# Half of the gate multiplies of PEER routing moved from ScalarE to GpSimd

## The chip, the cores and the metric

The kernel runs on one core of a Trainium2 chip. The metric is the device time of one execution in microseconds (us). The engines are named as the profile names them: PE (TensorE), DVE (VectorE), ACT (ScalarE), POOL (GpSimd) and SP (SyncE, which here only issues transfers).

## The reference, cut to what matters

Two decoder layers are run for 512 prompt tokens and 64 sample tokens. Each layer ends in a PEER block: every token picks, for each of 8 heads, 16 of 128 x 128 experts with a softmax gate, so 128 experts and 128 gates per token.

```python
tv, ti = lax.top_k(cand, PK_TOPK)
eidx = jnp.take_along_axis(cidx, ti, axis=-1).reshape(TB, PK_HEADS * PK_TOPK)
gate = jax.nn.softmax(tv, axis=-1).reshape(TB, PK_HEADS * PK_TOPK)
act = jax.nn.gelu(jnp.einsum('td,tjd->tj', xb, u_tab[eidx]).astype(jnp.float32), approximate=False)
return jnp.einsum('tj,tjd->td', (gate * act).astype(xb.dtype), v_tab[eidx])
```

## The kernel before, in words

For 384 of the tokens the kernel does not gather experts. It builds, per token, a dense 128 x 128 table of gates (expert row by expert column) and stores it in DRAM (`g_scratch`), from where the next stage reads it. Building that table is the routing stage that the change touches. It runs once in each layer.

A token's table is a product of two one-hot matrices: A holds, for each of its 128 chosen experts, a one at the expert's row index, and B the gate at its column index; PE multiplies them. Eight tokens make an octet; 16 octets make a block of 128 tokens; three blocks make the stage (48 octets, `NOCT`). For an octet `o`:

- DVE compares `iota` with the routed indices and writes A and B of eight tokens at once, 128 x 2048 (`onehots`, L1899). There are four buffers (`ABs`, `NAB = 4`), so octet `o` waits until PE is through with octet `o - 4` (`g_done`).
- ACT multiplies each of the eight B tiles, 128 x 128, in place by the token's gate, a column of `routeT` (`gated`, L1863), eight instructions.
- PE makes eight products into two PSUM banks (L1842). Two pairs of banks take turns, so it waits for the eviction of octet `o - 2` (`g_out`).
- ACT evicts the two banks (`evicted`, L1872) into the staging tile that SP stores (L1990).

ACT's order in a block is written out by hand: `gated(m)`, then `evicted(m - 1)`, and at the block's end `evicted` of the last octet, then `routes_out` (L1857), which copies the next block's transposed routes out of PSUM. DVE starts the octets of block n only after `routes_out(n)` (semaphore `t_out`). Between the octets of blocks 0 and 1, DVE also works out the routes of the next block (compare L1961, multiply L1966, reduce L1970) and the routes of 64 late tokens (`late`). Block 2 has hardly anything besides the octets. POOL has no instruction in this stage. It works in other stages: splitting weights (L330), masks (L1252) and indirect gathers.

What is called block 0, 1 and 2 below is the stretch in which DVE makes the one-hots of that block.

Of the kernel before, what the change touches and what calls it, by code (L numbers as in the profile page):

```python
# [24 lines left out]
ALU = mybir.AluOpType  # L25
# [3 lines left out]
P = 128  # L29
# [130 lines left out]
def bc(ap, axis, n):  # L160

    shape = list(ap.shape)
    shape.insert(axis, n)
    return ap.unsqueeze(axis).broadcast_to(shape)


def trunk(nc, t):

    ctx = ExitStack()
    with ctx:  # L170
# [25 lines left out]
        def C(name, i=None):  # L196
            o, n = CONST[name]
            return cst[:, o:o + n] if i is None else cst[:, o + i * 64:o + (i + 1) * 64]
# [58 lines left out]
        with stage(nc, "consts_in", "x_in", "steps", "rel_copied", "rel_mm", "rel_row", "rel_out", "rel_in", "own_ready") as (  # L257
# [3 lines left out]
            @block.sync  # L261
            def _(sp):
                sp.dma_start(relb, t["rel_bias"]).then_inc(consts_in, 16)
                sp.dma_start(onehot, t["buckets"]).then_inc(consts_in, 16)
                sp.dma_start(fut, t["future"]).then_inc(consts_in, 16)
                sp.dma_start(cst[:, :], t["consts"]).then_inc(consts_in, 16)
                sp.dma_start(x_sb[:, 0:4, :], t["x_prompt"].rearrange("(i p) d -> p i d", p=P)).then_inc(x_in, 16)
                sp.dma_start(x_sb[0:64, 4, :], t["x_sample"]).then_inc(x_in, 16)

                sp.wait_ge(rel_row, 2 * H)  # L270
                sp.dma_start(rd, r4.rearrange("p h n -> p (h n)")).then_inc(rel_out, 16)
                sp.wait_ge(rel_out, 16)
                for h in range(H):
                    sp.dma_start(bias_p[:, h, :], bass.AP(rd.tensor, h * RP + 127, [[H * RP - 1, P], [1, 512]])).then_inc(rel_in, 16)
                    for c in range(2):
                        r = h * 16 + c * 8
                        sp.dma_start(bias_s[r:r + 8, :], bass.AP(rd.tensor, h * RP + 255, [[H * RP - 1, 8], [1, PAST + NEW]])).then_inc(rel_in, 16)
                sp.wait_ge(rel_in, 12 * 16)
                sp.wait_ge(x_in, 32)
# [29 lines left out]
        with nc.Fori(0, DEPTH) as layer:  # L309
# [929 lines left out]
            with stage(nc, "em_ready", "p1_done", "p1_out", "tt_done", "t_ready") as (  # L1239
# [16 lines left out]
                def _(pe):  # L1256
                    for n in range(FIRST):
                        _, m, g = steps[n]
                        pe.wait_ge(em_ready, m + 1)
                        if n >= 2:  # L1260
                            pe.wait_ge(t_ready, 2 * (n - 1))
                        for x, c, j, p in per_head(g):
                            last = pe.matmul(ps[p, n % 2, x:x + CH], tm(Em[m])[p, c, j], C("id64")[p], start=True, stop=True)
                        last.then_inc(p1_done, 1)
# [382 lines left out]
            with stage(nc, "keys_in", "wq_in0", "wq_in1", "hi_ready", "lo_ready", "q_done", "q_out", "s_done", "s_out", "v_steps", "ranked") as (  # L1647
# [75 lines left out]
                def _(dve):  # L1723
# [59 lines left out]
            OCT = 8  # L1783
            NOCT = GTOK // OCT
# [6 lines left out]
            routeT = rest[:, 2688:3840].rearrange("p (k t) -> p k t", k=3)  # L1791
# [18 lines left out]
            NAB = 4  # L1810
            ABs = [a.rearrange("p (m t n) -> p m t n", m=2, t=OCT)
                   for a in (arena[:, 9728:11776], arena[:, 11776:13824], rest[:, 4096:6144], rest[:, 6144:8192])]
            gd = t["g_scratch"]
            with stage(nc, "v_steps", "shifted", "exp_done", "route_ready", "t_done", "t_out",
                       "onehots_ready", "b_ready", "g_done", "g_out", "g_saved0", "g_saved1",
                       "late_in", "late_shifted", "late_exp", "late_rows", "late_turned", "first_in") as (
                    block, v_steps, shifted, exp_done, route_ready, t_done, t_out,
                    onehots_ready, b_ready, g_done, g_out, g_saved0, g_saved1,
                    late_in, late_shifted, late_exp, late_rows, late_turned, first_in):
                g_saved = (g_saved0, g_saved1)  # L1820
                PER = P // OCT

                @block.tensor
                def _(pe):
                    def turn(n):
                        pe.wait_ge(route_ready, n + 1)
                        if n >= 1:
                            pe.wait_ge(t_out, n)
                        for k in range(3):
                            last = pe.transpose(ps[:, 0, k * P:(k + 1) * P], route[:, k, n], C("ident"))  # L1830
                        last.then_inc(t_done, 1)

                    pe.sem_inc(g_out, 4)
                    turn(0)
                    for n in range(3):
                        with pe.Fori(0, PER // NAB) as o4:
                            for s in range(NAB):
                                o = o4 * NAB + (n * PER + s)
                                pe.wait_ge(g_out, o * 2 + 2)
                                pe.wait_ge(b_ready, o + 1)  # L1840
                                for k in range(OCT):
                                    last = pe.matmul(ps[:, 4 + 2 * (s % 2) + k // 4, (k % 4) * P:(k % 4 + 1) * P], ABs[s][:, 0, k], ABs[s][:, 1, k],  # L1842
                                                     start=True, stop=True)
                                    if k % 4 == 3:
                                        last.then_inc(g_done, 1)
                        if n < 2:
                            turn(n + 1)
                    pe.wait_ge(late_rows, 1)
                    for p in (lower, upper):
                        last = pe.matmul(ps[p, 1, 0:SAMP], l_row[p, 0], C("id64")[p], start=True, stop=True, skip_group_check=True)  # L1850
                    last.then_inc(late_turned, 1)

                @block.scalar
                def _(act):
                    def routes_out(n):
                        act.wait_ge(t_done, n + 1)
                        act.copy(routeT[:, :, n * P:(n + 1) * P], ps[:, 0, 0:3 * P].rearrange("p (k t) -> p k t", k=3)).then_inc(t_out, 1)  # L1857

                    def gated(o):
                        act.wait_ge(onehots_ready, o + 1)  # L1860
                        for k in range(OCT):
                            b = ABs[o % NAB][:, 1, k]
                            last = act.mul(b, b, routeT[:, 2, o * OCT + k:o * OCT + k + 1])  # L1863
                        last.then_inc(b_ready, 1)

                    def evicted(o):
                        for v in (2 * o, 2 * o + 1):
                            g, q = v // (TG // 4), v % (TG // 4)
                            if q == 0:
                                act.wait_ge(g_saved[g % 2], g // 2 * 16 + 16)  # L1870
                            act.wait_ge(g_done, v + 1)
                            act.copy(stg[:, g % 2, :, q * 4:q * 4 + 4], ps[:, 4 + q % 4, :].rearrange("p (t e) -> p e t", t=4)).then_inc(g_out, 1)  # L1872

                    for sg in range(2):
                        act.sem_inc(g_saved[sg], 16)
                    act.wait_ge(shifted, 1)
                    act.activation(ex, ex, ACT.Exp).then_inc(exp_done, 1)
                    routes_out(0)
                    for n in range(3):
                        for m in range(PER):  # L1880
                            gated(n * PER + m)
                            if m:
                                evicted(n * PER + m - 1)
                        evicted(n * PER + PER - 1)
                        if n < 2:
                            routes_out(n + 1)
                        if n == 1:
                            act.wait_ge(late_shifted, 1)
                            act.activation(l_ex, l_ex, ACT.Exp).then_inc(late_exp, 1)
# [647 lines left out]
```

## Time and profile before

| | |
|---|---|
| median of 3 runs | 5017.39 us (5013.69 to 5023.82) |
| time of the profiled execution | 5016.14 us |
| its span in the trace | 5014.3 us |
| busy: PE, DVE, ACT, POOL | 4091.1, 2958.1, 1601.4, 1225.9 us |
| routing stage, first layer | about 1102 to 1309 us of the span |
| routing stage, second layer | about 3592 to 3799 us of the span |

The profiled execution took 1.84 us more than its span, which lies outside the first and last instruction. The busy time is an average over stages with different limits; what the stage at hand is bound by is read in the stage.

### The profile page before, as it was taken

Reading aid. Unit: us, or ns where it says so; the run is one execution under the profiler, and the core shown is the slowest. Engines: PE = TensorE matmul, PEld = TensorE weight load, DVE = VectorE, ACT = ScalarE, POOL = GpSimd, SP = SyncE. Lnnn points to the kernel's source line nnn. Section 1 sums busy time; section 2 is a strip of 40 time slices with the busy share of each in tenths; the row PEclk is TensorE's granted clock in tenths of the full one; section 3 lists DMA queues with packets and bytes.
Section 4 is the critical chain, followed back from the end, with each engine's and each line's share of the span. In section 5 each row is a group of like instructions: output and inputs, shape, how many; then the busy total and the mean of one; then the engine's idle time right before and its main releaser. Section 6 shows DMA issues by size and latency. Waiting matters only on the chain. (4 is left out here: it accounts for less than half of the span.)

```text
span 5014.3 us, 78540 instructions
## 1 busy us (share of the span) xinstructions
PE 4091.1 (82%) x30622; PEld 3544.5 (71%) x30622; DVE 2958.1 (59%) x5464; ACT 1601.4 (32%) x2972; POOL 1225.9 (24%) x856
## 2 busy tenths in 40 slices
PE   6956384856799999999979654948567999999998
PEld 5945383755699888877779444847456998888776
DVE  2064635498688766644420646355986887666444
ACT  2131211228633333322221312112285333333222
POOL 2300021210025544423322001112000255443332
PEclk9976686878999999999989667779789999999999
DMA  3211001202569999978721200012025799998786
GB/s 108 66 50 40 2 12 44 70 10 122 191 218 356 365 337 336 328 255 314 267 76 58 68 15 2 11 44 79 10 126 195 252 363 351 338 340 306 271 313 247
DMA packets 362024, 871.83 MB, mean 174 GB/s; under 512 B 25728, under 2 KB 180160, under 8 KB 357792
## 3 DMA queue, kind: packets, MB, share of 16 engines
q1 hardware_dynamic: 250848, 464.67, 27.3%
q0 software_dynamic: 110592, 402.70, 21.3%
q8 instruction: 152, 2.49, 0.2%
q10 hardware_dynamic: 320, 1.05, 0.1%
q14 instruction: 112, 0.92, 0.1%
HBM read 805.56 MB, written 61.58 MB: 173 GB/s over the span
## 5 line engine op out<-in xcount | busy, mean ns | idle before, releaser
L2214 PE MATMUL ps<-w_split,c_split 128*128 128x512 f32 x4608 | 1105.8, 393 | 0.0
L154 PE MATMUL ps<-x_split,w_split 128*128 128x384 f32 (+1 forms) x3104 | 1017.6, 328 | 79.8 <-PEq L130 49.9
L2214 PEld LDWEIGHTS ps<-w_split,c_split 128*128 128x128 f32 x4608 | 855.1, 188 | 251.4 <-issue 82.2
L156 PE MATMUL ps<-x_split,w_split 128*128 128x384 f32 (+1 forms) x3104 | 1002.1, 323 | 0.0
L155 PE MATMUL ps<-x_split,w_split 128*128 128x384 f32 (+1 forms) x3104 | 1001.2, 323 | 0.0
L154 PEld LDWEIGHTS ps<-x_split,w_split 128*128 128x128 f32 x3104 | 586.8, 189 | 176.1 <-issue 91.5
L155 PEld LDWEIGHTS ps<-x_split,w_split 128*128 128x128 f32 x3104 | 587.0, 189 | 5.4
L156 PEld LDWEIGHTS ps<-x_split,w_split 128*128 128x128 f32 x3104 | 586.6, 189 | 0.0
L2302 DVE CUSTOM_DVE_ANT_0 arena<-arena 128x1024 f32<-128x1024 f32 x384 | 467.9, 1220 | 47.4 <-DMA arena<-pk_u_rows,arena 26.9
L2129 ACT CAST w_split<-arena 128x1024 fp32r<-128x1024 f32 x256 | 268.7, 1050 | 644.0 <-PE ps L2214 643.7
L2176 POOL DMA_INDIRECT arena<-pk_u_rows,rows_sb x256 | 334.1, 1305 | 483.9 <-DVE arena L2302 468.3
L2286 DVE TENSOR_TENSOR w_split<-arena,w_split 128x1024 fp32r<-128x1024 f32 x256 | 313.1, 1223 | 209.0 <-ACT w_split L2129 207.9
L2176 POOL DMA_INDIRECT arena<-pk_u_rows,arena x128 | 174.1, 1360 | 954.4 <-POOLq L130 548.6
L2187 POOL DMA_INDIRECT arena<-pk_v,rows_sb x256 | 259.0, 1012 | 496.5 <-PE ps L2225 433.2
L330 POOL TENSOR_TENSOR w_split<-arena,w_split 128x2048 fp32r<-128x2048 f32 (+1 forms) x54 | 246.6, 4571 | 528.5 <-ACT w_split L324 528.5
L1842 PE MATMUL ps<-arena 128*128 128x128 f32 x1536 | 226.6, 310 | 148.7 <-ACT arena L1863 148.5
L2135 ACT ACTIVATE arena<-ps 128x384 f32<-128x384 f32 x256 | 125.8, 492 | 642.3 <-PE ps L156 642.3
L2282 DVE TENSOR_TENSOR w_split<-arena,w_split 128x1024 fp32r<-128x1024 f32 x256 | 312.4, 1220 | 25.5 <-ACT w_split L2123 25.5
L1842 PEld LDWEIGHTS ps<-arena 128*128 128x128 f32 x1536 | 209.8, 220 | 166.1 <-ACT arena L1863 166.1
L154 PE MATMUL ps<-w_split,x_split 128*128 128x256 f32 x800 | 228.4, 286 | 113.8 <-POOL w_split L330 113.8
L2370 DVE TENSOR_TENSOR x_sb<-x_sb,ps 128x512 f32<-128x512 f32 x192 | 131.3, 684 | 293.6 <-PE ps L2225 293.5
L2123 ACT CAST w_split<-arena 128x1024 fp32r<-128x1024 f32 x256 | 267.7, 1046 | 32.1 <-SPq L2106 17.7
(432 smaller groups left out, 5974.3 us busy)
## 6 DMA issues: line engine op xcount, KB each, us to landing
arena<-pk_u SPq DMA_DIRECT2D x256, 512.0 KB, 7.3
arena<-pk_v SPq DMA_DIRECT2D x256, 512.0 KB, 6.3
g_scratch<-arena SPq DMA_DIRECT2D x24, 2048.0 KB, 6.3
arena<-w_in SPq DMA_DIRECT2D x28, 1024.0 KB, 5.4
arena<-g_scratch SPq DMA_DIRECT2D x32, 768.0 KB, 11.5
x_split<-g_scratch SPq DMA_DIRECT2D x32, 768.0 KB, 11.5
arena<-pk_wq SPq DMA_DIRECT2D x16, 1024.0 KB, 6.2
arena<-cache_k SPq DMA_DIRECT2D x32, 256.0 KB, 2.7
```

Of the source, the lines that this page charges most:

```text
L154: pe.matmul(out, lhi, rhi, start=(n == 0), stop=False)
L155: pe.matmul(out, lhi, rlo, start=False, stop=False)
L156: last = pe.matmul(out, llo, rhi, start=False, stop=(n == len(terms) - 1))
L1842: last = pe.matmul(ps[:, 4 + 2 * (s % 2) + k // 4, (k % 4) * P:(k % 4 + 1) * P], ABs[s][:, 0, k], ABs[s][:, 1, k], start=True, stop=True)
L2123: act.copy(us[:, s, 0], u_raw[:, s]).then_inc(u_hi, 1)
L2129: act.copy(vs[:, s, 0], v_raw[:, s]).then_inc(v_hi, 1)
L2176: pool.indirect_dma_start(u_got[:, n % RING], None, u_rows, bass.IndirectOffsetOnAxis(ap=rowid[i][:, j:j + 1], axis=0)).then_inc(f_u[n % R ...
L2187: pool.indirect_dma_start(v_got[q % 2][:, g], None, v_rows, bass.IndirectOffsetOnAxis(ap=rowid_t[LATE if q < QUADS[0] else 0][:, tok:tok + ...
L2214: done = pe.matmul(ps[:, 1 + 2 * j + n, :], c_of[hc], vs[:, s, hv, n * 512:(n + 1) * 512], start=first and m == 0, stop=last and m == 2, s ...
L2282: dve.tensor_tensor(us[:, s, 1], u_raw[:, s], us[:, s, 0].bitcast(F32), ALU.subtract).then_inc(u_ready, 1)
L2286: dve.tensor_tensor(vs[:, s, 1], v_raw[:, s], vs[:, s, 0].bitcast(F32), ALU.subtract).then_inc(v_ready, 1)
L2302: dve.tensor_tensor_reduce(out=u_got[:, n % RING], in0=u_got[:, n % RING], in1=near_x[i], scale=1.0, scalar=0.0, op0=ALU.mult, op1=ALU.add ...
```

## The change

Octets with an odd number are no longer gated by ACT. POOL multiplies them: one TENSOR_TENSOR of 128 x 1024 in place of eight ACT instructions, with the gates broadcast along the columns. POOL waits for the same semaphore (`onehots_ready`) as ACT did. PE waits for odd octets on a new semaphore, `b_ready_odd`, and counts both by pairs. Evictions stay on ACT, all of them. DVE's and SP's programs stay as they are.

```diff
@@ PE @@
                                 pe.wait_ge(g_out, o * 2 + 2)
-                                pe.wait_ge(b_ready, o + 1)
+                                pe.wait_ge(b_ready_odd if s % 2 else b_ready, o4 * (NAB // 2) + (n * PER // 2 + s // 2 + 1))
@@ POOL @@
+                @block.gpsimd
+                def _(pool):
+                    for o in range(1, NOCT, 2):
+                        pool.wait_ge(onehots_ready, o + 1)
+                        b = ABs[o % NAB][:, 1]
+                        pool.tensor_tensor(b, b, bc(routeT[:, 2, o * OCT:(o + 1) * OCT], 2, P), ALU.mult).then_inc(b_ready_odd, 1)
@@ ACT @@
                     def gated(o):
+                        if o % 2:
+                            return
                         act.wait_ge(onehots_ready, o + 1)
```

ACT's instructions at the start of block 0, before the change (L1857 copies the routes, L1863 gates, L1872 evicts):

```order
L1857 COPY arena<-ps 128x3x128
L1863 ACTIVATE arena<-arena 128x128 x16
L1872 COPY arena<-ps 128x128x4 x2
L1863 ACTIVATE arena<-arena 128x128 x8
L1872 COPY arena<-ps 128x128x4 x2
L1863 ACTIVATE arena<-arena 128x128 x8
```

The same place after it (L1864 copies the routes, L1872 gates, L1881 evicts):

```order
L1864 COPY arena<-ps 128x3x128
L1872 ACTIVATE arena<-arena 128x128 x8
L1881 COPY arena<-ps 128x128x4 x2
L1872 ACTIVATE arena<-arena 128x128 x8
L1881 COPY arena<-ps 128x128x4 x4
L1872 ACTIVATE arena<-arena 128x128 x8
```

Where ACT gated one octet and evicted one in turn, it now gates one and then evicts two: the last of the pair before and the even one that it has just gated.

POOL's instructions from the last weight split before the stage (L330) on, after the change; L1858 is the new multiply, and L126 and L129 belong to the hand-over between stages:

```order
L330 TENSOR_TENSOR w_split<-arena,w_split 128x2048 x6
L126 UNCONDITIONAL_BRANCH
L129 ISA x11
L1853 UNCONDITIONAL_BRANCH
L1858 TENSOR_TENSOR arena<-arena 128x1024 x24
L126 UNCONDITIONAL_BRANCH
```

POOL had nothing between the weight split and the gathers of the next stage, and now has 24 multiplies there.

## Rows read from the trace of the kernel before

**Rows 1.** Busy time by engine in blocks 0, 1 and 2, first layer.
```profile
1120.80:1186.70 65.90, 38.51 (x259) 35.68 (x259) 59.30 (x63) 53.95 (x161) 0.00 (x0) 0.84 0.23 96
1186.70:1251.70 65.00, 39.36 (x259) 36.44 (x259) 56.24 (x30) 54.00 (x162) 0.00 (x0) 0.84 0.31 129
1251.70:1308.80 57.10, 35.01 (x260) 32.09 (x260) 37.07 (x21) 53.23 (x162) 0.00 (x0) 0.94 0.45 184
```
**Rows 2.** DVE in order of time: start, length, instruction, idle before; both layers.
```profile
1175.49 4.50 DVE L1899 TENSOR_TENSOR arena<-cst,arena 128x2048 f32<-128x2048 f32 x2
...
1186.77 2.29 DVE L1961 TENSOR_TENSOR arena<-cst,arena 128x2048 f32<-128x2048 f32 x1 [6.18 <-ACT arena L1857]
...
1238.77 4.49 DVE L1899 TENSOR_TENSOR arena<-cst,arena 128x2048 f32<-128x2048 f32 x2
1251.74 13.30 DVE L1899 TENSOR_TENSOR arena<-cst,arena 128x2048 f32<-128x2048 f32 x6 [8.48 <-ACT arena L1857]
...
1265.78 2.29 DVE L1899 TENSOR_TENSOR arena<-cst,arena 128x2048 f32<-128x2048 f32 x1
...
3677.03 2.29 DVE L1961 TENSOR_TENSOR arena<-cst,arena 128x2048 f32<-128x2048 f32 x1 [6.64 <-ACT arena L1857]
...
3742.09 11.10 DVE L1899 TENSOR_TENSOR arena<-cst,arena 128x2048 f32<-128x2048 f32 x5 [8.57 <-ACT arena L1857]
```
**Rows 3.** The one-hot line of DVE: length in ns, least, median and most.
```profile
L1899 DVE TENSOR_TENSOR arena<-cst,arena x48: 2281/2285/2294, 1123.0 to 1295.1; 128x2048 f32<-128x2048 f32 x48
```
**Rows 4.** ACT in order of time: end of block 0, and block 2.
```profile
1181.11 2.45 ACT L1863 ACTIVATE arena<-arena 128x128 f32<-128x128 f32 x8
1183.46 1.05 ACT L1872 COPY arena<-ps 128x512 f32<-128x512 f32 x2
...
1185.70 0.59 ACT L1872 COPY arena<-ps 128x512 f32<-128x512 f32 x1 [0.31 <-PE ps L1842]
1186.18 0.48 ACT L1857 COPY arena<-ps 128x384 f32<-128x384 f32 x1
...
1254.07 4.78 ACT L1863 ACTIVATE arena<-arena 128x128 f32<-128x128 f32 x16 [2.20 <-DVE arena L1899]
...
1308.32 0.59 ACT L1872 COPY arena<-ps 128x512 f32<-128x512 f32 x1 [0.31 <-PE ps L1842]
```
**Rows 5.** PE in order of time: the last octet of block 0.
```profile
1183.61 2.05 PE L1842 MATMUL ps<-arena 128*128 128x128 f32 x16 [1.24 <-ACT arena L1863]
```
**Rows 6.** SP's transfers in order of time: the last stores, the next stage's first load.
```profile
1297.26 12.02 SPq L1990 DMA_DIRECT2D g_scratch<-arena  x2
1317.07 0.62 SPq L2087 DMA_DIRECT2D arena<-g_scratch  x1
```
**Rows 7.** POOL's two-input line at 1024 elements: busy us, mean ns.
```profile
L330 POOL TENSOR_TENSOR w_split<-arena,w_split 128x1024 fp32r<-128x1024 f32 x2 | 4.8, 2397 | 14.5 <-ACT w_split L324 14.5
```
**Rows 8.** Two DVE lines elsewhere: length in ns, least, median and most.
```profile
L1748 DVE TENSOR_TENSOR arena<-arena x16: 939/940/5295, 975.3 to 3581.7; 128x768 f32<-128x768 f32 x16
L386 DVE TENSOR_SCALAR arena<-x_sb,small x20: 745/750/5035, 39.3 to 3413.1; 128x1024 f32<-128x1024 f32 x20
```
**Rows 9.** DVE in order of time, where POOL multiplies (last row: where it doesn't).
```profile
41.27 9.94 DVE L386 TENSOR_SCALAR arena<-x_sb,small 128x1024 f32<-128x1024 f32 x2
...
961.45 0.68 DVE L1733 MAX8 arena<-arena 128x8 f32<-128x128 f32 x3
...
1023.69 5.29 DVE L1748 TENSOR_TENSOR arena<-arena 128x768 f32<-128x768 f32 x1
...
1089.97 0.68 DVE L1733 MAX8 arena<-arena 128x8 f32<-128x128 f32 x3
```
**Rows 10.** POOL in order of time at the same places.
```profile
40.82 4.94 POOL L330 TENSOR_TENSOR w_split<-arena,w_split 128x2048 fp32r<-128x2048 f32 x1 [10.56 <-ACT w_split L324]
...
961.07 4.60 POOL L330 TENSOR_TENSOR w_split<-arena,w_split 128x2048 fp32r<-128x2048 f32 x1 [28.77 <-ACT w_split L324]
...
1023.58 4.59 POOL L330 TENSOR_TENSOR w_split<-arena,w_split 128x2048 fp32r<-128x2048 f32 x1 [10.62 <-ACT w_split L324]
```

More of the change, by code:

```diff
@@ L1815, in trunk @@
                        "onehots_ready", "b_ready", "g_done", "g_out", "g_saved0", "g_saved1",
-                       "late_in", "late_shifted", "late_exp", "late_rows", "late_turned", "first_in") as (
+                       "late_in", "late_shifted", "late_exp", "late_rows", "late_turned", "first_in", "b_ready_odd") as (
                     block, v_steps, shifted, exp_done, route_ready, t_done, t_out,
                     onehots_ready, b_ready, g_done, g_out, g_saved0, g_saved1,
-                    late_in, late_shifted, late_exp, late_rows, late_turned, first_in):
+                    late_in, late_shifted, late_exp, late_rows, late_turned, first_in, b_ready_odd):
                 g_saved = (g_saved0, g_saved1)
```

## The prediction

> **What bounds the kernel now.** The chain that ended last covers only a quarter of the span and doesn't reach the routing stage, so I read the stage itself: first the busy time by engine in its three blocks, then DVE, ACT and PE in order of time. In blocks 0 and 1, DVE is busy for 59.30 of 65.90 us and 56.24 of 65.00 us; in block 2 only for 37.07 of 57.10, while ACT has 53.23 [rows 1]. So two blocks are DVE's and the third is ACT's. What DVE lacks to a full block is one wait at its end: the last one-hots of block 0 end at 1179.99 and the next block starts at 1186.77, 6.78 later; in block 1 it is 1243.26 to 1251.74, 8.48 [rows 2]. In that tail ACT gates the last octet, PE multiplies it, and ACT evicts it and copies the routes [rows 4, 5]. The end of block 2 is the end of the stage: the last store is issued behind the last eviction, and the next stage's first load some 8 us after that [rows 6], so whatever the stage gains or loses goes into the total. The stage is run twice, and the rows of the second layer are like those of the first (its two tail waits are 0.46 and 0.09 us longer [rows 2]).
>
> **What the change does to ACT.** Gating an octet takes ACT 2.35 us (1181.11 to 1183.46), and half of that goes. What stays is a loop: gate an even octet, wait for PE's product of it, evict it, gate the next. From the end of gating to the end of the second eviction's turn it is 1183.46 to 1186.18, 2.72 us [rows 4]. So ACT could do a pair of octets in 2.35 + 2.72 = 5.07 us.
>
> **What POOL's multiply costs by itself.** The trace has no multiply with this operand pattern. The nearest row is a two-input POOL instruction of the same size, 2.40 us [rows 7]. I take that. One per pair of octets leaves POOL far from full.
>
> **What POOL's multiply does to DVE.** This is the term that decides. The one-hot compare reads two operands from SBUF and takes 2281 to 2294 ns each time in this stage, where POOL is silent [rows 3]. Elsewhere a DVE instruction of that kind, L1748, takes 0.94 us, but once 5.29 [rows 8]: it is the one at 1023.69, issued 0.11 us after a POOL multiply had begun at 1023.58, which ran for 4.59 [rows 9, 10]. DVE stood until POOL was through. At the start of the kernel DVE had instructions queued back to back (L386, 0.75 us alone [rows 8]) as POOL came in with two multiplies in a row. Two of the DVE instructions took 9.94 together, and POOL's first 4.94 where 4.60 is the length elsewhere [rows 9, 10]. So the two engines took turns: POOL waited for the DVE instruction under way, went ahead of the next, and DVE got one in before POOL's second. DVE lost about 5.03 - 0.75 = 4.28 us to a multiply of 4.60, some 0.3 less than its length; for L1748 it was 4.46 of 4.59. Instructions with one input go on: three MAX8 beside a POOL multiply take 0.68, as they do without one [rows 9].
> The one-hots stand back to back, so L386 is the nearest case: I take 2.40 - 0.3 = 2.1 us for each multiply that holds up DVE, with 2.0 and 2.3 as bounds. The Trainium skill ("SBUF — State Buffer", section "Who interferes with whom") says that a DVE instruction with two SBUF inputs contends with a POOL instruction that reads SBUF, and that the later of the two is blocked for the whole of the other. By that rule each costs the full 2.40, and the 17 or so per layer would make the total about 10 us longer than my sum; the rows show a little less than the whole.
>
> **The sum, block by block.** POOL's turn for an odd octet comes when its one-hot is done; by then DVE has begun its next instruction, so POOL goes in after that one.
> Block 0: behind octets 1, 3 and 5 stand two-input instructions of 2.2 us (L1961, L1966): three times 2.1. Behind octet 7 stand two reduces with one input, 4.4 us, which hide it. Behind octet 9 stand two short copies and then a two-input add: 1.9. Behind 11 and 13 the late tokens' MAX8 and searches, 4.3 us each, hide it. Together 8.2. Behind octet 15 DVE waits anyway. The tail is then POOL's 2.40, two hand-overs of about 0.15 together, and from PE's start to DVE's next block 1183.61 to 1186.77, 3.16 [rows 2, 5]: 5.7 in place of 6.78, so 1.1 is won. Block 0: +7.1.
> Block 1: octets 1, 3, 5 as before; 7 hidden; behind 9 and 11 stand two-input instructions (L1932, L1933), behind 13 a short one and then the next one-hot. Six times 2.1 = 12.6; the tail is 5.7 in place of 8.48, 2.8 won. Block 1: +9.8.
> Block 2: DVE's own work is 16 one-hots at 2.20 from start to start and 0.74 of small work between [rows 2], 36.0; seven multiplies go in before the last one-hot, 14.7. Then POOL 2.40 and 0.15, and from PE's start to the end of the last eviction 1183.61 to 1186.29, 2.68 [rows 4, 5]: 55.9. Before, it was 1251.74 to 1308.91, 57.2 [rows 2, 4]. Block 2: -1.3. A pair costs DVE and POOL 4.40 + 2.1 = 6.5 us, more than ACT's 5.07, so DVE sets the pace here too, and nearly all of ACT's gain is given back.
> First layer +15.6; second layer, with its slightly longer tails won back, +15.1. Against the profiled execution of 5016.14 that is 5046.8, so 5047. That execution lies 1.25 below the median of the three runs.
> At no cost: the new semaphore and PE's other wait (PE has 4.1 us of work in a pair of 6.5), and ACT's double evictions (while POOL and PE do the odd octet). The four buffers hold: PE is through with an octet more than a one-hot's time before DVE needs its buffer again. Were that cover gone, DVE would wait on `g_done`.
>
> **The rivals.**
> A, no turns between POOL and these compares (their second input is a small broadcast row, unlike L1748's): then only tails and ACT's rhythm count. Tails: -1.1 and -2.8. Block 2: from the first gating at 1254.07 seven pairs of 5.07, then 2.35, one PE octet of 2.05 and a last tail of 2.7, and some 1.7 for PE's slow first octet: 44.3 in place of 54.8 [rows 4, 5], -10.5. That gives -14.4 and -14.9 in the two layers: 4987. It decides if a one-hot next to a multiply stays at 2.29. L1748's row speaks against it. 0.07.
> B, turns, but DVE goes first whenever it has a next instruction, so POOL gets in only where DVE reads one input or waits for a buffer. Then DVE comes to a halt at every fourth octet in block 2, for POOL's 2.40 and PE's octet with its hand-overs, 4.65 in all, three times, and two multiplies wait for the end: +0.5. In blocks 0 and 1 the reduces and the late tokens' work hide more: about +4.3 and +7.0. Some +23 in both layers: 5039. L386, which was interrupted between queued instructions, speaks against it. 0.13.
> C, the reduces don't hide octet 7's multiply (no row shows a reduce beside POOL): 2.1 more in four blocks, 5055. By the Trainium skill (same section) a reduce never contends on this chip, and C falls away. 0.08.
> D, the multiply is so much slower with its broadcast operand that more is lost: at 2.7 us, 0.3 more at 17 places and three tails a layer, 5059. 0.05.
>
> **How the numbers follow.** My forecast has 0.67. A measurement of this kernel can tell about 0.2%, 10 us, from no change. The bounds of 2.0 and 2.3 for a hold-up move the forecast by -3 to +7; B lies at 5039, C at 5055 and D at 5059. The range of 5032 to 5060 holds the forecast, B, C and most of D, and leaves out A. Slower by over 0.2%: forecast, B, C and D, less a little of B, 0.90; within 0.2%: a weak form of B or of A, 0.04; faster: A, 0.06.
>
> **What would show it.** Right: of the one-hot line's 48 in a layer some 14 are near 4.3 us and the rest at 2.29; L1961, L1966 and the reduces keep their lengths; POOL's multiplies are 2.4 us long by the least, and up to 4.6 where they wait for DVE; ACT idles more, before its gating, on DVE; blocks 0, 1 and 2 take about 73, 75 and 56 us. Wrong: a one-hot line that stays at 2.29 (A); DVE idle on PE at every fourth octet (B); reduces of 4.4 us (C); a least POOL length well over 2.4 (D).

## The result, and the profile after

The changed kernel takes 5027.35 us (median of 9 runs), the kernel before 5014.6 (median of 9). The ratio is 1.0025, with a 95% interval from 1.0013 to 1.0036: slower, the way that was forecast, by 12.8 us where some 30 were forecast. The time lies 4.65 us under the low end of the range. One of the nine runs took 10372 us and has no part in the ratio.

The three blocks of the first layer in the changed kernel, by engine, answer to [rows 1]:

```profile
1118.60:1192.80 74.20, 43.40 (x259) 41.04 (x259) 67.78 (x63) 37.11 (x98) 21.13 (x8) 0.74 0.20 85
1192.80:1264.40 71.60, 41.67 (x259) 39.34 (x259) 66.13 (x31) 37.08 (x98) 22.94 (x8) 0.81 0.28 117
1264.40:1316.80 52.40, 35.14 (x260) 32.92 (x260) 47.79 (x21) 36.76 (x97) 27.05 (x8) 0.90 0.50 200
```

The columns are the stretch and its length, then busy time of PE, PE's weight loads, DVE, ACT and POOL, PE's granted clock as a share of the full one, and DMA. Block 0 grew by 8.3 us and block 1 by 6.6, block 2 shrank by 4.7; forecast were +7.1, +9.8 and -1.3. ACT lost a third of its busy time in each block, and DVE, to which nothing was added, is busy some 8 to 11 us longer in each.

DVE in order of time in the changed kernel (L1908 is the one-hots, L1970 the next block's route compare, L1979 its reduce, L1914 a copy for the late tokens):

```profile
1125.25 2.29 DVE L1970 TENSOR_TENSOR arena<-cst,arena 128x2048 f32<-128x2048 f32 x1
1127.45 6.19 DVE L1908 TENSOR_TENSOR arena<-cst,arena 128x2048 f32<-128x2048 f32 x2
...
1150.17 4.47 DVE L1979 TENSOR_REDUCE arena<-arena 128x128 f32<-128x2048 f32 x2
...
1159.20 1.90 DVE L1914 COPY arena<-arena 64x128 f32<-64x128 f32 x1
...
1180.09 4.49 DVE L1908 TENSOR_TENSOR arena<-cst,arena 128x2048 f32<-128x2048 f32 x2
...
1192.80 2.29 DVE L1970 TENSOR_TENSOR arena<-cst,arena 128x2048 f32<-128x2048 f32 x1 [5.92 <-ACT arena L1864]
...
1254.66 4.48 DVE L1908 TENSOR_TENSOR arena<-cst,arena 128x2048 f32<-128x2048 f32 x2
1264.37 16.70 DVE L1908 TENSOR_TENSOR arena<-cst,arena 128x2048 f32<-128x2048 f32 x6 [5.23 <-ACT arena L1864]
...
1283.16 28.91 DVE L1908 TENSOR_TENSOR arena<-cst,arena 128x2048 f32<-128x2048 f32 x10
```

POOL's multiplies at three of these places:

```profile
1125.41 3.88 POOL L1858 TENSOR_TENSOR arena<-arena 128x1024 f32<-128x1024 f32 x1 [83.77 <-DVE arena L1908]
...
1133.71 3.88 POOL L1858 TENSOR_TENSOR arena<-arena 128x1024 f32<-128x1024 f32 x1 [4.43 <-DVE arena L1908]
...
1150.33 1.90 POOL L1858 TENSOR_TENSOR arena<-arena 128x1024 f32<-128x1024 f32 x1 [4.43 <-DVE arena L1908]
```

And the two lines' lengths, least, median and most in ns:

```profile
L1858 POOL TENSOR_TENSOR arena<-arena x48: 1894/3344/3880, 1125.4 to 3810.7; 128x1024 f32<-128x1024 f32 x48
...
L1908 DVE TENSOR_TENSOR arena<-cst,arena x96: 2275/2285/3987, 1120.8 to 3806.7; 128x2048 f32<-128x2048 f32 x96
```

This is the taking of turns that was forecast. The multiply that is issued at 1125.41 finds DVE in the two-input L1970, waits for it, and is done at 1129.29; the one-hots behind take 6.19 for two in place of 4.49, so 1.70 is lost. The multiply at 1150.33 meets the reduces and takes 1.90, and the reduces take 4.47, as they did before. The ten one-hots at the end of block 2 take 28.91, where ten at 2.20 would take 22.1. Here only the size is off: alone, the multiply is 1.90 us long and not 2.40, and a hold-up 1.70 and not 2.1.

The tail of block 0 went the other way. It was to shrink from 6.78 to 5.7 us; it is 1184.58 to 1192.80, 8.2. PE's last two octets of the block and the clock in that stretch:

```profile
1184.91 6.79 PE L1842 MATMUL ps<-arena 128*128 128x128 f32 x32 [2.67 <-ACT arena L1872]
```
```profile
1184.90:1191.50 6.60, 6.59 (x32) 6.59 (x33) 1.95 (x2) 2.66 (x5) 1.68 (x1) 0.53 0.00 0
```

Two octets took 6.79 us, where one took 2.05 before [rows 5]: a granted clock of 0.53 is near the lower of the two levels, 1.2 GHz, and PE had stood 2.67 us before them, and 4.91 before the pair ahead of that. So the last even octet was not through when POOL was done with the odd one, and the odd one ran slowly too.

### The profile page after: what moved, and what is told of

Same layout as the page of the kernel before. It is cut to its first block and busy times, and to the rows that moved or that the text cites. A ratio compares the mean times of both kernels' runs of the same rounds, so it can differ in the third digit from the quotient of the medians.

```text
span 5029.0 us, 78206 instructions
## 1 busy us (share of the span) xinstructions
PE 4093.2 (81%) x30622; PEld 3554.5 (71%) x30622; DVE 3015.8 (60%) x5464; ACT 1499.6 (30%) x2588; POOL 1361.9 (27%) x904
## 5 line engine op out<-in xcount | busy, mean ns | idle before, releaser
L2138 ACT CAST w_split<-arena 128x1024 fp32r<-128x1024 f32 x256 | 268.7, 1050 | 649.1 <-PE ps L2223 648.7
L330 POOL TENSOR_TENSOR w_split<-arena,w_split 128x2048 fp32r<-128x2048 f32 (+1 forms) x54 | 246.5, 4570 | 531.3 <-ACT w_split L324 531.3
L1842 PE MATMUL ps<-arena 128*128 128x128 f32 x1536 | 238.5, 324 | 156.5 <-ACT arena L1872 129.9
L1842 PEld LDWEIGHTS ps<-arena 128*128 128x128 f32 x1536 | 225.0, 235 | 170.5 <-ACT arena L1872 138.7
L1252 POOL TENSOR_TENSOR arena<-arena,cst 128x1152 f32<-128x1152 f32 x24 | 63.3, 2650 | 810.3 <-SPq L126 754.2
## 6 DMA issues: line engine op xcount, KB each, us to landing
x_split<-g_scratch SPq DMA_DIRECT2D x32, 768.0 KB, 11.3
```

Of the source, the lines that this page charges most:

```text
L330: pool.tensor_tensor(w_part(s, 1)[:, :, 0:width], raw[:, s, :, 0:width], w_part(s, 0)[:, :, 0:width].bitcast(F32), ALU.subtract).then_inc( ...
L2138: act.copy(vs[:, s, 0], v_raw[:, s]).then_inc(v_hi, 1)
```

## The experiments

Eight kernels were run. The routing stage is taken from SP's first copy in it to the first load of the next stage; the rest of the span holds all other stages, which no kernel here alters.

| kernel | stage, layer 1 | layer 2 | rest of the span | time, median us | ratio to before [95%] |
|---|---|---|---|---|---|
| before | 214.94 | 215.50 | 4583.9 | | |
| changed | 225.14 | 225.12 | 4578.7 | 5027.35 | 1.0025 [1.0013, 1.0036] |
| e1, odd gates left out | 203.64 | 201.32 | 4577.8 | 4984.6 | 0.994 [0.9925, 0.9956] |
| e2, idle multiplies added | 229.89 | 231.46 | 4578.2 | 5045.93 | 1.0065 [1.0048, 1.0081] |
| e3, changed, iota in PSUM | 207.67 | 207.70 | 4583.7 | 5004.08 | 0.9985 [0.9971, 0.9999] |
| e4, before, iota in PSUM | 215.02 | 215.02 | 4576.9 | 5014.3 | 1.0001 [0.9989, 1.0013] |
| e5, multiplies behind the last product | 235.96 | 236.06 | 4584.9 | 5058.74 (one run) | |
| e6, POOL where free | 201.57 | 201.59 | 4584.9 | 4983.78 | 0.9932 [0.9917, 0.9947] |
| e7, PE kept busy | 225.02 | 225.10 | 4578.3 | 5030.18 (one run) | |
| e8, idle plain multiplies | 235.21 | 235.34 | 4582.0 | 5051.05 | 1.0067 [1.0049, 1.0085] |

Each ratio is against runs of the kernel before on the same chip (medians there: 5011.03 for e1 to e4, 5017.15 for e5 to e8); it need not be the quotient of the two medians, which lies inside the interval each time. The rest of the span differs by 8 us between profiles, without any change in it: that is how far a difference of the stages and one of the medians may lie apart.

**e1: ACT's relief alone.** The changed kernel without POOL.

```diff
-                @block.gpsimd
...
-                                pe.wait_ge(b_ready_odd if s % 2 else b_ready, ...)
+                                if s % 2:
+                                    pe.wait_ge(onehots_ready, o + 1)
+                                else:
+                                    pe.wait_ge(b_ready, ...)
```


> The changed kernel without GpSimd's multiplies: the gates of odd octets are left out, PE waits for their one-hots alone. Theory (GpSimd and the compares of VectorE take turns at reading SBUF, and that is what the change costs): the one-hot line stays at 2.29 us throughout, the tails shrink by 1.1 and 2.8 us, block 2 by some 10, so about 4987 us, ratio 0.994 to 0.996. Rival (the loss comes from PE, which stands longer between octets and falls to its lower clock, and from the longer chain behind each octet): the evictions come late here too, and the ratio is 0.998 to 1.001.

It measured 0.994. Its one-hots, as the grouped lines show them (count, busy us, mean ns, idle before):

```profile
L1904 DVE TENSOR_TENSOR arena<-cst,arena 128x2048 f32<-128x2048 f32 x96 | 215.1, 2285 | 17.8 <-ACT arena L1860 13.4 <-PE ps L1845 4.0
```

So ACT's relief is worth 30 us by the ratio and 25.5 by the two stages, near what rival A priced, and the changed kernel's loss hangs on POOL's multiplies. The tail of block 0 is longer here too in the first layer, 7.55 us of idle time where the kernel before has 6.18 [rows 2], at a clock of 0.61:

```profile
1183.04 2.29 DVE L1966 TENSOR_TENSOR arena<-cst,arena 128x2048 f32<-128x2048 f32 x1 [7.55 <-ACT arena L1860]
```
```profile
1175.20:1183.00 7.80, 7.04 (x35) 6.81 (x35) 0.26 (x2) 3.64 (x7) 0.00 (x0) 0.61 0.00 0
```

The second layer of the same execution doesn't have it. There PE stood as long before its last pair of octets and was granted its full clock; the pair took 3.84 us in place of 6.72, and DVE's wait is 4.67:

```profile
1175.22 6.72 PE L1845 MATMUL ps<-arena 128*128 128x128 f32 x32 [2.74 <-ACT arena L1868]
```
```profile
3653.38 3.84 PE L1845 MATMUL ps<-arena 128*128 128x128 f32 x32 [2.78 <-ACT arena L1868]
```
```profile
3653.30:3657.10 3.80, 3.72 (x33) 3.72 (x34) 0.32 (x2) 2.73 (x6) 0.00 (x0) 1.00 0.00 0
```

And e5's profile has the long tail in both layers, 8.1 and 8.2 us, though its stage up to PE's last product is that of the kernel before, but for one memset on POOL:

```profile
1188.14 2.29 DVE L1979 TENSOR_TENSOR arena<-cst,arena 128x2048 f32<-128x2048 f32 x1 [7.51 <-ACT arena L1875]
```
```profile
1180.30:1186.90 6.60, 6.54 (x33) 6.54 (x34) 0.30 (x2) 4.95 (x14) 0.00 (x0) 0.54 0.00 0
```

So PE's clock at this place differs between layers and between executions, with the change and without it. Whether the change makes the low clock likelier is not shown.

**e2: POOL's load alone.** The kernel before, with multiplies on memory that nobody reads.

```diff
+                @block.gpsimd
+                def _(pool):
...
+                    for o in range(1, NOCT, 2):
+                        pool.wait_ge(dummy, o // 2 + 1)
+                        pool.wait_ge(onehots_ready, o + 1)
+                        pool.tensor_tensor(d, d, bc(routeT[:, 2, o * OCT:(o + 1) * OCT], 2, P), ALU.mult).then_inc(dummy, 1)
```


> The kernel before, ScalarE gating all octets, with 24 multiplies of the same form added on GpSimd on memory that nobody reads; nothing waits for them. Theory: each holds up a two-input instruction of VectorE by 1.7 us, block 0 is longer by about 6.8 us, block 1 by about 8, block 2 not (ScalarE sets its pace), so +15 in each layer and a ratio of 1.005 to 1.007. Rival: nobody waits for GpSimd, so 1.000.

1.0065: nobody waits for these multiplies, and they cost 33 us by the ratio. The stage is 15.0 and 16.0 us longer, 31 in all. Two one-hots behind one of them:

```profile
1126.78 6.18 DVE L1909 TENSOR_TENSOR arena<-cst,arena 128x2048 f32<-128x2048 f32 x2
```

That is the changed kernel's row, without the change's chain. e1 and e2 together are the change taken apart. By the stage of the first layer it is -11.3 for ACT's relief and +15.0 for POOL's presence, together +3.7, against +10.2 measured for both. What is missing to the sum, 6.5, stands in block 2, from its first one-hot to the small cast behind it: 56.9 us before, 46.2 with ACT's relief alone, 56.6 with POOL's load alone, since ACT sets the pace there and covers it, and 52.2 with both. Apart they make -10.9, together -4.7, which is 6.2 us.

**e3 and e4: one operand of the compare out of SBUF.** The iota row is copied once per stage to a free PSUM bank, and the one-hots read it there; e3 on the changed kernel, e4, as a control, on the one before.

```diff
+                    st.did(dve.tensor_copy(ps[:, 2, 0:P], C("iota")))
...
-                            dve.tensor_tensor(ABs[o % NAB], bc(bc(C("iota"), 1, OCT), 1, 2), ...
+                            dve.tensor_tensor(ABs[o % NAB], bc(bc(ps[:, 2, 0:P], 1, OCT), 1, 2), ...
```


> The changed kernel with the iota row that the one-hots are compared with kept in PSUM, so that the compare has only one operand in SBUF. Theory: the one-hot line is 2.3 us at most throughout, GpSimd still waits behind the two-input route compares, the hold-ups are gone and the kernel is faster than the one before: ratio 0.994 to 0.997. Rival (chain and PE clock): as the changed kernel, 1.002 to 1.003.

> Control: the kernel before with the iota row in PSUM. Both: one-hots at 2.28 us, ratio 0.999 to 1.001. If reading PSUM is slower for this compare, the one-hot line shows it and the ratio goes over 1.001.

e4 is at 1.0001; the compare is as long from PSUM as from SBUF (2283 ns on average, first line; a median of 2285 before [rows 3]). In e3 it stays short beside POOL (second line):

```profile
L1899 DVE TENSOR_TENSOR arena<-ps,arena 128x2048 f32<-128x2048 f32 x96 | 215.8, 2283 | 34.9 <-PE ps L1842 17.5 <-ACT arena L1857 17.0
```
```profile
L1908 DVE TENSOR_TENSOR arena<-ps,arena 128x2048 f32<-128x2048 f32 x96 | 214.6, 2281 | 12.4 <-ACT arena L1864 10.4 <-PE ps L1842 1.6
```

So the mechanism holds for exactly the operand that was moved. The time, 0.9985, is faster than the changed kernel but short of the 0.994 to 0.997 that was expected: I had not counted the late tokens' instructions in DVE's program, which still read SBUF where POOL comes in:

```profile
1150.35 1.90 DVE L1914 COPY arena<-arena 64x128 f32<-64x128 f32 x1
...
1219.04 2.80 DVE L1942 TENSOR_TENSOR arena<-arena 128x1024 f32<-128x1024 f32 x1
...
1237.53 1.86 DVE L1946 TENSOR_SCALAR arena<-arena,cols_sb 128x64 f32<-128x64 f32 x1
```

Without POOL these take 0.22, 1.23 and 0.25. With a second L1942, they are 6.4 us in each layer. The tail of block 0, 6.9 us where 5.7 was forecast, is 1.2 more.

**e5: what makes the multiply short.** On the kernel before, behind the stage's last product, with DVE idle.

```diff
+                        pool.tensor_tensor(d, d, g, ALU.mult).then_inc(dummy, 1)
...
+                        pool.tensor_tensor(d, d, cst[:, 0:OCT * P].rearrange("p (t n) -> p t n", t=OCT), ALU.mult).then_inc(dummy, 1)
...
+                        pool.tensor_tensor(d, d, g, ALU.subtract).then_inc(dummy, 1)
...
+                        pool.tensor_tensor(d, d, cst[:, 0:OCT * P].rearrange("p (t n) -> p t n", t=OCT), ALU.subtract).then_inc(dummy, 1)
```


> The kernel before; after the stage's last product GpSimd makes twelve more multiplies of 128 x 1024 on memory that nobody reads, VectorE idle: multiply and subtract, each with the gates broadcast along the columns and with a plain second operand of 1024 elements. Theory (the broadcast operand makes it short): 1.90 us with the broadcast gates and 2.40 us with the plain operand, for both operations. Rival (the result's type makes it short, float32 instead of the rounded type of the nearest row): 1.90 us for all four. Second rival (the operation): multiply 1.90, subtract 2.40. The time of the kernel says nothing, since the stage waits for these.

In order of time, the first four:

```profile
1309.93 1.90 POOL L1862 TENSOR_TENSOR arena<-arena 128x1024 f32<-128x1024 f32 x1 [189.57 <-PE ps L1850]
1311.90 2.34 POOL L1864 TENSOR_TENSOR arena<-arena,cst 128x1024 f32<-128x1024 f32 x1
1314.32 1.90 POOL L1866 TENSOR_TENSOR arena<-arena 128x1024 f32<-128x1024 f32 x1
1316.30 2.34 POOL L1868 TENSOR_TENSOR arena<-arena,cst 128x1024 f32<-128x1024 f32 x1
```

The broadcast operand makes it short, whatever the operation: 1.90 against 2.34. The last 0.06 to the 2.40 of [rows 7] is not explained; there the result has the rounded type.

**e8: the same load with the longer multiply.** As e2, with the plain operand.

```diff
-                        pool.tensor_tensor(d, d, bc(routeT[:, 2, o * OCT:(o + 1) * OCT], 2, P), ALU.mult).then_inc(dummy, 1)
+                        pool.tensor_tensor(d, d, cst[:, 0:OCT * P].rearrange("p (t n) -> p t n", t=OCT), ALU.mult).then_inc(dummy, 1)
```


> As the kernel with 24 multiplies added that nobody waits for, but with a plain second operand in place of the broadcast gates. Theory: the multiply is 2.40 us long instead of 1.90, a hold-up 2.1 to 2.2 instead of 1.7, so blocks 0 and 1 together are some 5 us longer than with the broadcast operand: ratio 1.008 to 1.010. Rival (its length does not decide): as with the broadcast operand, 1.0065.

The longest one-hot goes from 3984 ns in e2 to 4455:

```profile
L1909 DVE TENSOR_TENSOR arena<-cst,arena x96: 2274/2284/4455, 1124.6 to 3821.7; 128x2048 f32<-128x2048 f32 x96
```

A hold-up is thus 4.455 - 2.284 = 2.17 us, the forecast's 2.1, and the stage is 5.3 and 3.9 us longer than e2's. The ratio, 1.0067, is not the 1.008 to 1.010 that was expected, and within its interval no larger than e2's; by the times alone this run would be inconclusive, and the rows decide it.

**e7: PE kept busy in the changed kernel.**

```diff
+                                if s % 2 == 0:
+                                    for k in range(8):
+                                        pe.matmul(ps[:, 3, 0:P], C("ident"), C("ident"), start=True, stop=True)
                                 pe.wait_ge(g_out, o * 2 + 2)
```


> The changed kernel with eight products that nobody reads on PE before each even octet, where it waits for the gates. Theory (the tail of block 0 was long because PE, having stood between the pairs, ran at its lower clock): PE's granted clock in that tail rises from 0.53 to over 0.8, and the tail from the end of the last one-hot to the next block falls from 8.2 to below 7 us. Rival (the tail is long for GpSimd's sake): it stays at 8.2 whatever the clock.

The tail of block 0 is 1180.93 to 1186.21, 5.3 us, at a granted clock of 1.00, the upper level of 2.4 GHz:

```profile
1181.20:1185.00 3.80, 3.73 (x33) 3.73 (x34) 2.01 (x2) 2.73 (x6) 1.73 (x1) 1.00 0.00 0
```

It is as long in the second layer. So the long tail is the clock's, and without the low clock it would have been what the forecast has with a POOL multiply of 1.90, 5.2. As a remedy it is worth nothing: the added products stand in PE's way elsewhere (the wait at the end of block 1 grows from 5.23 to 6.83 us) and the stage keeps its length.

**e6: POOL only where it holds up nobody.** From e3; POOL takes the last octet of blocks 0 and 1 and the odd octets of block 2, ACT the rest.

```diff
+                on_pool = (PER - 1, 2 * PER - 1) + tuple(range(2 * PER + 1, NOCT, 2))
...
-                    for o in range(1, NOCT, 2):
+                    for o in on_pool:
+                        pool.wait_ge(b_ready_odd, o // 2)
...
-                        if o % 2:
+                        if o in on_pool:
                             return
...
-                        last.then_inc(b_ready, 1)
+                        last.then_inc(b_ready_odd if o % 2 else b_ready, 1)
```


> Iota row in PSUM, and GpSimd only where it holds up nobody: the last octet of blocks 0 and 1, and the odd octets of block 2; ScalarE gates the rest as before. Theory: blocks 0 and 1 keep their length but for tails shorter by 1.1 and 2.8 us, block 2 shrinks by 10.8 as it did with the iota row in PSUM, -14.7 in each layer: ratio 0.993 to 0.996, faster than all kernels so far. Rival (something else than hold-ups cost the changed kernel its gain): no better than the changed kernel with the iota row in PSUM, 0.998 to 1.000.

0.9932, faster than both kernels, and the stage is 13.4 and 13.9 us shorter than before, where 14.7 was expected. The ends of blocks 0 and 1:

```profile
1176.44 4.49 DVE L1910 TENSOR_TENSOR arena<-ps,arena 128x2048 f32<-128x2048 f32 x2
...
1186.30 2.29 DVE L1973 TENSOR_TENSOR arena<-cst,arena 128x2048 f32<-128x2048 f32 x1 [3.19 <-ACT arena L1866]
...
1238.23 4.48 DVE L1910 TENSOR_TENSOR arena<-ps,arena 128x2048 f32<-128x2048 f32 x2
1249.75 13.28 DVE L1910 TENSOR_TENSOR arena<-ps,arena 128x2048 f32<-128x2048 f32 x6 [7.04 <-ACT arena L1866]
```

The tails are 5.4 and 7.0 us (before 6.78 and 8.48), and the one-hots of block 2 keep their 2.20 from start to start.

## Why the prediction was wrong

**Right: what bounds the stage, and the mechanism.** DVE sets the pace of blocks 0 and 1, ACT that of block 2; with POOL at work, DVE sets it in all three. The two engines take turns at instructions with two SBUF operands, in the order that L386 showed: rival A is refuted by the one-hot rows, and so is B, as DVE never stood for PE at every fourth octet. The reduces hid the multiply behind octet 7 and the late tokens' searches those behind 11 and 13, so C fell as well. The number of hold-ups was right, 17 in a layer; three of them fell on a small instruction ahead of the one that I had named (L1914, L1946, L1953). "Instructions with one input go on" was too wide, though: it held for MAX8, the searches and the reduces, but the copy L1914 was held up for 1.7 us and the TENSOR_SCALAR L1946 for 1.6, and L386 [rows 8] is itself a TENSOR_SCALAR. The count did not change, since a two-input instruction stood right behind each. L1748, which I had at 4.46, lost 5.29 - 0.94 = 4.35 by its length [rows 8].

**Wrong in size: "I take 2.40 - 0.3 = 2.1 us for each multiply that holds up DVE, with 2.0 and 2.3 as bounds".** The step that failed is the first term of it, POOL's 2.40 from the nearest row [rows 7]. That row has two full operands; the new multiply has one that is broadcast, and e5 measured 1.90 for it and 2.34 for the other form. The 0.3 that I took off measured 0.2 (1.90 to 1.70). I had D, the multiply slower for its broadcast operand, among the rivals, and nothing for its being faster, so its length was open to one side only. By blocks, the hold-ups before the last one-hot came to 6.8, 9.8 and 11.6 us, where 8.2, 12.6 and 14.7 were forecast: 7.3 us less in a layer. The tails of blocks 1 and 2 are shorter than forecast by 0.5 us each, as POOL's multiply is. e8 shows the forecast's own term with the longer multiply: 2.17.

**Wrong: the tail of block 0, "5.7 in place of 6.78".** I had PE's octet at 2.05 us and the one before it done in time. In the changed kernel PE ran at a clock of 0.53 in that tail, in both layers, and it took 8.2 us. That is 2.5 us the other way in a layer; e7 has 5.3 with PE's clock at 1.00. It can't be put down to the change alone: the kernel before has this tail at 6.8 and 7.2 us in its own profile, at clocks of 1.00 and 0.70 (below), and at 8.1 and 8.2 in e5's, at 0.54. The 6.78 that I started from was the short end of that spread.

```profile
1180.30:1185.50 5.20, 3.94 (x32) 3.75 (x33) 0.26 (x2) 4.80 (x13) 0.00 (x0) 1.00 0.00 0
3670.10:3675.80 5.70, 5.39 (x33) 5.10 (x34) 0.26 (x2) 4.80 (x13) 0.00 (x0) 0.70 0.00 0
```

**The sum mended.** 15.6 - 7.3 - 1.0 + 2.5 = 9.8 for the first layer; its stage measured +10.2, and that of the second +9.6. From 5016.14, +19.8 gives 5035.9, which is inside the range; the profiled execution of the changed kernel has a span of 5029.0, since the rest of it was 5.1 us shorter, and the medians differ by 12.8. So the hold-ups and the tail account for the stage; that the median fell out of the range hangs on the 7 us between these 19.8 and the 12.8 of the medians. With e5's two tails in the kernel before, some 2 of them would go, an estimate from these rows. The rest of the span varies by 8 us among the profiles of the table, with both signs, so I read what is left as the spread of the other stages. That is not shown: whether a part of it belongs to the change stays open.

**"ACT's gain is given back" was right:** e1 has it, 30 us by the ratio and 25.5 by the stages, and e6 keeps 34 and 27.3 by placing POOL where DVE isn't the bound or isn't held up.

**The Trainium skill** ("SBUF — State Buffer", section "Who interferes with whom") was borne out in the places that the forecast used. DVE's compare with one operand in PSUM was not held up at all (e3), the reduces neither, and one-input copies and a tensor_scalar from SBUF to SBUF were (L1914 from 0.22 to 1.90), as the same section says for copies and tensor_scalar in their two-port modes; which mode these ran in, no row here shows. Blocking for the whole instruction would be 1.90 us; the rows show 1.70.

## What to carry to other kernels

Work that is moved to GpSimd is not free for VectorE: before moving it, list what VectorE has queued behind the point where GpSimd comes in, and count an instruction with two operands in SBUF as held up by nearly the whole GpSimd instruction, a copy or a TENSOR_SCALAR from SBUF to SBUF as held up too, a reduce or a search as cover. A moved operand can take the conflict away at no cost, as the iota row in PSUM did, and a stage whose blocks have different limits is better changed block by block. When the length of a new instruction is taken from a row with another operand pattern, leave room on both sides. And take a wait that hangs on PE's clock from more than one layer and execution: the tail of block 0 is 6.8 us in one profile of the same program and 8.1 in another.

## What the runs showed of the hardware that I had not expected

A GpSimd TENSOR_TENSOR of 128 x 1024 float32 takes 1.90 us with one operand broadcast along its inner dimension and 2.34 us with two full operands; multiply and subtract are alike. A VectorE copy of only 64 x 128, 0.22 us alone, waits for a GpSimd multiply like a large compare does. And PE's granted clock at one place of a program is not fixed by what PE did just before: in the two layers of e1 the last two octets of block 0 took 6.72 and 3.84 us, after idle times of 2.74 and 2.78 us.
